# A transformer block with a learned key selector: index weights and index key projected by one 72-column operand

### Which function is being tuned?

```python
# h: [1, 256, 1024]; w_in: [1024, 3*1024 + 512 + 64 + 8]
proj = jnp.einsum('bsd,de->bse', h, w_in)
qa, ka, va, qi, ki, wi, qb, kb, vb, qc, kc, vc = jnp.split(proj, offsets, axis=-1)
# qi: 8 index heads of 64; ki: one index key of 64; wi: one weight for each of the 8 index heads
...
rel = jnp.einsum('bthe,bse->bhts', qib, ki).astype(jnp.float32)
score = jnp.einsum('bth,bhts->bts', wib.astype(jnp.float32), jax.nn.relu(rel)) * idx_scale
score = jnp.where(kpos[None, None, :] <= tpos[None, :, None], score, -jnp.inf)
_, sel = lax.top_k(score, topk)
```

### What does the change do?

The index key and the index weights are projected together: one stationary operand of 72 columns (64 of the key, 8 of the weights) against the 256 tokens, 24 products, no key columns twice. The products of 8 columns are gone. The key comes out in partitions 0 to 63 and is copied to partitions 64 to 127 by a transfer in SBUF, issued by SyncE in its row of weight loads, behind that of chunk 6. The index weights come out as 8 rows with the tokens along the free axis; they are parked in an unused part of `pT`, turned by two TensorE transposes behind chunk 3, and copied to `wi` by VectorE. `relevance` waits for the transfer instead of ScalarE's copy.

```diff
--- before.py
+++ after.py
@@ -217,6 +217,8 @@
         gulo_ready = sem("gulo_ready")
         d_done = sem("d_done")
         x_ready = sem("x_ready")
+        ki_low = sem("ki_low")
+        ki_both = sem("ki_both")
         proj_done = sem("proj_done")
         proj_act = sem("proj_act")
         proj_dve = sem("proj_dve")
@@ -301,6 +303,8 @@
         ACC_L = NF + MID + NF
 
         NB = 3
+        KW = HD + H_I
+        wiT = pT[HD:KW, 0, 0:2, :].rearrange("p a h -> p (a h)")
         GROUPS = [H_A * HD, H_B * HD, H_C * HD]
         NN = 4 * TT
 
@@ -363,6 +367,10 @@
                             sp.wait_ge(split_done[m % NSLOT], turn(l, U_IN + m // NSLOT) + 1)
                     fill(n % NSLOT, turn(l, U_IN + n // NSLOT), chunk_cols(raw[n % NSLOT], w),
                          v_in[:, bass.ds(k_in, KT), col:col + w], waited=n in (QA - 1, QA))
+                    if n == 6:
+
+                        sp.wait_ge(ki_low, l + 1)
+                        sp.dma_start(kiT[HD:2 * HD, :], kiT[0:HD, :]).then_inc(ki_both, 16)
                 for n, (k0, nk) in enumerate(OUT_CHUNKS):
                     fill(n % NSLOT, turn(l, U_OUT + n // NSLOT),
                          raw[n % NSLOT][:, 0:nk * D].rearrange("p (k n) -> p k n", k=nk), v_out[:, bass.ds(l * KT + k0, nk), :])
@@ -489,8 +497,7 @@
                 if CHUNKS[n][0] == "ki":
                     r = chunk_cols(raw[slot])
                     w = chunk_cols(whi[slot])
-                    pieces = [(w[:, :, 0:HD], r[:, :, 0:HD]), (w[:, :, HD:2 * HD], r[:, :, 0:HD]),
-                              (w[:, :, P:P + H_I], r[:, :, HD:HD + H_I])]
+                    pieces = [(w[:, :, 0:KW], r[:, :, 0:KW])]
                 split_hi(slot, turn(l, U_IN + n // NSLOT), pieces)
 
             def evacuate(l, n):
@@ -504,8 +511,8 @@
                 if kind == "qi":
                     last = act.activation(qk1[:, 2 * part:2 * part + 2, :], both, ACT.Copy)
                 elif kind == "ki":
-                    act.activation(kiT[:, :], bank[:, 0:S], ACT.Copy)
-                    last = act.activation(wi[:, :, :], bank[:, S:S + TT * H_I].rearrange("p (t h) -> p t h", t=TT), ACT.Copy)
+                    act.activation(kiT[0:HD, :], bank[0:HD, 0:S], ACT.Copy).then_inc(ki_low, 1)
+                    last = act.activation(wiT, bank[HD:KW, 0:S], ACT.Copy)
                 elif kind in ("qb", "kb"):
                     last = act.activation((qbT if kind == "qb" else kbT)[:, :, :], both, ACT.Copy)
                 else:
@@ -838,8 +845,7 @@
                 pieces = None
                 if CHUNKS[n][0] == "ki":
                     r, w, v = chunk_cols(raw[slot]), chunk_cols(whi[slot]), chunk_cols(wlo[slot])
-                    pieces = [(v[:, :, 0:HD], r[:, :, 0:HD], w[:, :, 0:HD]), (v[:, :, HD:2 * HD], r[:, :, 0:HD], w[:, :, HD:2 * HD]),
-                              (v[:, :, P:P + H_I], r[:, :, HD:HD + H_I], w[:, :, P:P + H_I])]
+                    pieces = [(v[:, :, 0:KW], r[:, :, 0:KW], w[:, :, 0:KW])]
                 split_lo(slot, turn(l, U_IN + n // NSLOT), pieces)
 
             def head_norm(l, n):
@@ -991,6 +997,8 @@
                     if n == 4:
                         off = (AHEAD + 2 * NF) * CT
                         read_modc(MODC_PRE + nth(l, MODC_L, 3), modc[:, off:off + 2 * CT], PVB[:, 0:2 * CT])
+                        dve.tensor_copy(wi[:, :, :], PVB[:, 8:8 + TT * H_I].rearrange("p (t h) -> p t h", t=TT))
+                        dve.drain()
                     if n == 4:
                         weigh(l, 0)
                         take_top(0, TOPK // 16)
@@ -1210,7 +1218,9 @@
                         for k in range(KT):
                             last = three(bank[:, t * CW:(t + 1) * CW], hhi[:, k, tok], hlo[:, k, tok], wh[:, k, :], wl[:, k, :], k == 0, k == KT - 1)
                 else:
-                    for ct in range(1 if kind == "ki" else 2):
+                    for ct in range(2):
+                        if kind == "ki":
+                            continue
                         if n == 0:
                             last = by_high(l, 1, bank[:, ct * S:(ct + 1) * S], wh[:, :, ct * P:(ct + 1) * P], wl[:, :, ct * P:(ct + 1) * P])
                             continue
@@ -1218,11 +1228,8 @@
                             cut = slice(ct * P, (ct + 1) * P)
                             last = three(bank[:, ct * S:(ct + 1) * S], wh[:, k, cut], wl[:, k, cut], hhi[:, k, :], hlo[:, k, :], k == 0, k == KT - 1)
                     if kind == "ki":
-                        for t in range(TT):
-                            tok = slice(t * P, (t + 1) * P)
-                            for k in range(KT):
-                                last = three(bank[:, S + t * H_I:S + (t + 1) * H_I], hhi[:, k, tok], hlo[:, k, tok],
-                                             wh[:, k, P:P + H_I], wl[:, k, P:P + H_I], k == 0, k == KT - 1)
+                        for k in range(KT):
+                            last = three(bank[0:KW, 0:S], wh[:, k, 0:KW], wl[:, k, 0:KW], hhi[:, k, :], hlo[:, k, :], k == 0, k == KT - 1)
                 last.then_inc(proj_done, 1)
 
             def sum_squares(l, n):
@@ -1254,7 +1261,7 @@
 
             def relevance(l, j):
                 if j == 0:
-                    pe.wait_ge(proj_act, nth(l, NC - len(NORMED), 3))
+                    pe.wait_ge(ki_both, (l + 1) * 16)
                 t = 0 if j == 0 else 1
                 tok = slice(t * P, (t + 1) * P)
                 heads = {0: range(8), 1: range(4), 2: range(4, 8)}[j]
@@ -1357,6 +1364,9 @@
                     if n == 3:
 
                         pe.wait_ge(gate_read, nth(l, NB, 2))
+                        pe.wait_ge(proj_act, nth(l, NC - len(NORMED), 3))
+                        for t in range(TT):
+                            pe.transpose(PVB[:, 8 + t * H_I:8 + (t + 1) * H_I], wiT[:, t * P:(t + 1) * P], ident[HD:KW, HD:KW])
                         for m in range(2):
                             last = sum_ada(nth(l, ACC_L, ACC_PRE + NF + m + 1), [m], PVB, m * CT)
                         last.then_inc(modc_done, 1)
```

### What does the profiler show before the change?

How to read it: one execution, slowest core, us unless ns; L and a number is a source line. 1 busy time by engine, 2 the same in 40 slices (tenths; PEclk the granted TensorE clock), 3 DMA queues, 4 the chain that set the end, 5 groups by cost and what they waited for, 6 DMA issues and landing times.

```text
span 1221.3 us, 20469 instructions
## 1 busy us (share of the span) xinstructions
PE 1163.4 (95%) x7948; PEld 1070.2 (88%) x7948; DVE 873.8 (72%) x1304; ACT 530.8 (43%) x685; POOL 64.4 (5%) x79
## 2 busy tenths in 40 slices
PE   6899999999998889999989999999999978999998
PEld 6899999989897779999979999998989866999996
DVE  7687888876864786667678887888687577655445
ACT  2244333443566454333453344335256555334432
POOL 2011100100000000000001011100000000000000
PEclk9999999988999889999988999999899978999999
DMA  9788899934510647777756988894633044765561
GB/s 305 247 293 299 302 311 320 319 121 146 166 59 18 234 136 241 249 253 247 250 196 209 329 302 297 298 351 151 204 122 103 6 163 155 246 195 164 169 210 69
DMA packets 160209, 258.24 MB, mean 211 GB/s; under 512 B 8333, under 2 KB 127117, under 8 KB 160159
## 3 DMA queue, kind: packets, MB, share of 16 engines
q1 hardware_dynamic: 140579, 182.12, 45.3%
q0 software_dynamic: 19584, 75.50, 18.4%
HBM read 256.56 MB, written 1.05 MB: 211 GB/s over the span
## 4 chain that ended last, share of the span: by engine, by line
PE 85%; DVE 6%; ACT 5%; DVEq 1%; DMA 1%; issue 1%; ACTq 0%; POOL 0%; POOLq 0%
PE bank L1071 18%; PE bank L1072 18%; PE bank L1073 18%; PE bank L1129 7%; PE bank L1130 7%; PE bank L1133 7%; PE bank L1089 2%; PE bank L1330 1%; DVE wlo L726 1%; PE bank L1249 1%; ACT hhi L465 1%; DMA ada<-in_w_ada_dram 1%; PE bank L1098 1%; ACT whi L423 1%; PE bank L1234 1%
## 5 line engine op out<-in xcount | busy, mean ns | idle before, releaser
L423 ACT ACTIVATE whi<-raw 128x2048 fp32r<-128x2048 f32 (+3 forms) x178 | 323.0, 1818 | 39.8 <-DMA raw<-in_w_gate_dram 11.9
L726 DVE TENSOR_TENSOR wlo<-raw,whi 128x2048 fp32r<-128x2048 f32 (+3 forms) x134 | 283.3, 2144 | 41.9 <-ACT whi L423 40.8
L1071 PE MATMUL bank<-hhi,whi 128*128 128x256 f32 x1008 | 289.9, 288 | 0.0
L1072 PE MATMUL bank<-hlo,whi 128*128 128x256 f32 x1008 | 287.6, 285 | 0.0
L1073 PE MATMUL bank<-hhi,wlo 128*128 128x256 f32 x1008 | 287.5, 285 | 0.0
L1071 PEld LDWEIGHTS bank<-hhi,whi 128*128 128x128 f32 x1008 | 196.2, 195 | 2.3 <-issue 1.8
L1072 PEld LDWEIGHTS bank<-hlo,whi 128*128 128x128 f32 x1008 | 196.0, 194 | 0.5 <-issue 0.5
L1073 PEld LDWEIGHTS bank<-hhi,wlo 128*128 128x128 f32 x1008 | 195.9, 194 | 0.0
L471 ACT ACTIVATE eb<-bank 128x512 f32<-128x512 f32 x44 | 26.3, 597 | 367.0 <-PE bank L1133 367.0
L684 DVE SCALAR_TENSOR_TENSOR room<-ada,cT,room 128x512 f32 (+3 forms) x266 | 170.1, 639 | 20.2
L1129 PE MATMUL bank<-hhi,whi 128*128 128x256 f32 x736 | 184.4, 287 | 0.0
(11 more groups left out here) (184 smaller groups left out, 1417.3 us busy)
## 6 DMA issues: line engine op xcount, KB each, us to landing
ada<-in_w_ada_dram POOLq DMA_DIRECT2D x68, 1024.0 KB, 5.8
raw<-in_w_gate_dram SPq DMA_DIRECT2D x44, 1024.0 KB, 5.6
raw<-in_w_up_dram SPq DMA_DIRECT2D x44, 1024.0 KB, 7.0
raw<-in_w_down_dram SPq DMA_DIRECT2D x44, 1024.0 KB, 6.5
raw<-in_w_in_dram SPq DMA_DIRECT2D x28, 1024.0 KB, 5.4
raw<-in_w_out_dram SPq DMA_DIRECT2D x8, 512.0 KB, 3.3
raw<-in_w_out_dram SPq DMA_DIRECT2D x4, 1024.0 KB, 4.8
LG<-in_b_ada_dram SPq DMA_DIRECT2D x6, 512.0 KB, 8.3
```

Source lines behind the costliest of these rows:

```text
L423: last = act.activation(dst, src, ACT.Copy)
L726: last = dve.tensor_tensor(dst, src, hi.bitcast(F32), ALU.subtract)
L1071: pe.matmul(ps, l_hi, r_hi, start=first, stop=False)
L1072: pe.matmul(ps, l_hi, r_lo, start=False, stop=False)
```

### How fast was the old version?

| | |
|---|---|
| median of 3 runs | 1221.44 us (1220.31 to 1224.39) |
| the profiled execution: its own time, its span | 1223.01 us, 1221.3 us |
| mean granted TensorE clock | 0.964 of full |
| busy: TensorE, VectorE, ScalarE, GpSimd | 1163.4 us (95%), 873.8 (72%), 530.8 (43%), 64.4 (5%) |
| the chain that ended last | TensorE 85%, VectorE 6%, ScalarE 5% |
| the copy of the index key out of PSUM (128x256), one | 0.383 us |
| a 1 MB load of `w_in`, from issue to landing, median | 5.4 us |
| read from HBM over the span | 211 GB/s |

### What was expected?

TensorE, busy back to back, was taken to bound the start of each mixing stage until VectorE's sum is due; 5.69 + 2.69 us, limited by that wait to 7.05 us per layer, twice gives 14.1 us: 1207.4 us, range 1203 to 1213.

### What happened to the run time?

Change in run time: -0.49%.

| | before | after |
|---|---|---|
| median of 12 executions each | 1222.98 us (1220.18 to 1228.46) | 1219.09 us (1210.43 to 1223.96) |
| ratio after/before | | 0.9951 (95% interval 0.9928 to 0.9974) |
| the profiled execution: its own time, its span | 1223.01 us, 1221.3 us | 1210.57 us, 1208.9 us |
| mean granted TensorE clock of it | 0.964 | 0.960 |

The kernel is faster by 0.49%, which is 6.0 us by the ratio (3.2 to 8.8 us by its interval; the medians themselves lie 3.9 us apart), where 14.1 us were forecast. The profiled execution is one of the fastest of the changed kernel and shows about twice that, so one trace doesn't stand for the median here.

A forecast was written before the change was run, and what follows sets the result against it.

The forecast's parts named there:

- the 48 products of 8 columns: Narrow products in each layer's mixing stage, 274.61 to 280.30; removing them was to take 5.69 us from TensorE's stream.
- the clock fall they bring: Half clock in the chunk after the narrow products: 8.45 us instead of 5.76, 2.69 us more per layer.
- waiting for VectorE's weighted sum: TensorE could reach the ada sums at 280.37, but VectorE's sum ends at 281.68, leaving 7.05 us per layer.
- the transposes and the transfer of the key rows hide: Two transposes fit in the 1.3 us wait; key rows land near 281, before relevance, even behind a 1 MB load.
- I expect no fall without the narrow products: Next chunk after the key stays at full clock, so TensorE reaches the ada sums 8.38 us earlier per layer.
- the gain should last to the end of the layer: Behind the sums and relevance, splits and loads follow TensorE's progress and move along, keeping 7.05 us per layer.
- if the clock still falls: Case of a clock fall despite the removal: gain near 8 to 10 us, 1212 us; no separate chance given.

### Why was the prediction wrong?

**What held.** The prediction said that the 48 products of 8 columns, which the change takes out, took 5.7 us per layer on TensorE, which bounds the stage; that the clock fall they bring costs the next chunk 2.7 us more; that about 1.3 us of this goes to waiting for VectorE's weighted sum, which doesn't move; and that the transposes and the transfer of the key rows hide. In the first layer of the first trace the chunk after the key ran at full clock in 5.8 us instead of 8.45. TensorE then waited for VectorE as foreseen, with the two transposes and the first sum inside the 1.3 us and 0.47 us left idle. The first product of the next chunk, behind the sums and relevance, came 7.35 us earlier, where 7.05 were forecast for the sums. The transfer landed after 1.9 us. With the narrow products left out of the kernel before and the key computed as before, the kernel took 1216.29 us (ratio 0.9937, 0.9905 to 0.9970), as the whole change does within the intervals (0.9951, 0.9928 to 0.9974). So the 72-column operand, the transposes and the transfer cost nothing that these runs can tell from zero, with some 4 us of room. The total of the forecast is rounded up by 0.1 us (1221.44 less 14.1 is 1207.3), which changes nothing.

**The step that failed.** "I expect no fall without the narrow products", and with it "the gain should last to the end of the layer". No fall came at the place of the removed products, but the forecast put all others at nothing. The gain of 7 us is there where the sums and relevance end, and then the clock falls again elsewhere. In four traces of the changed kernel, 5 of 8 layers had a new half-clock stretch just behind the sums and the first relevance, which made the stretch up to the third relevance 20.4 to 21.0 us instead of 19.5. Three of 8, against 1 of 6 before, had a half-clock stretch of 24 to 27 us in the tail of the attention, which made the tail 84.3 to 84.6 instead of 80.7 us. The mean granted clock over all timed executions went down, from 0.961 to 0.958, although two falls of 6.8 us each had been taken out of each execution; part of that lies in the opening of the kernel, ahead of all changed code, where all four traces of the changed kernel and one of three of the kernel before had 10.2 to 13.6 us at half clock. The prediction had the case "if the clock still falls" at 8 to 10 us of gain; by the ratio the gain was 6.0 us (3.2 to 8.8).

**The main cause of the missing gain is the stretch of light work with a wait that the change laid bare in TensorE's stream: filled, the kernel gained 15.1 us; left as it was, 6.0.** Before, the two sums of the modulation (the ada sums) stood behind a chunk slowed by the clock, and the sum of VectorE that they need had been done for 7 us (281.68 against 288.75). Now TensorE arrives early, does two small transposes and four products of one column, waits 0.47 us, does four more and then relevance: 3.0 us of light work (276.60 to 279.60) in place of 2.0 (288.75 to 290.72 before). With 8 useless products of 256 columns in that place, which take 1 us and leave no wait, the kernel took 1209.95 us, 0.9877 of the kernel before beside it (0.9828 to 0.9926): 15.1 us less, beside 14.1 forecast, with a mean clock of 0.967. All five of its executions took 1211.83 us or less, as 4 of 24 did without the filler. None of its four traced layers had a fall behind relevance, which 5 of 8 had without it.

**How much of that the traces account for.** The traced mixing stages took 191.1 us per layer before (mean of 6), 186.8 after (8) and 183.8 with the filler (4), so the gain of the two layers is 8.6 us and 14.6 us. The new fall behind relevance explains the smaller part of the 6.0 us between the two: 1.5 us in the stretch up to the third relevance, and up to 1 us more just ahead of it in three of the eight layers. The tail accounts for 2.8 us and the stretch ahead of relevance for 2.6 us, most of it from half-clock stretches around the start of the stage, which lie ahead of the filler. That these stayed away may be luck of a few traces or an effect of the filler further on; no run tells them apart. The 8.6 us are also more than the 6.0 us of the ratio: the four traced executions of the changed kernel took 1214.3 us in the mean, less than its medians of 1219.09 and 1215.77 us.

**What the parts are worth.** With the narrow products replaced by products of 256 columns that take about the same 0.12 us each, the kernel took 1217.24 us, 0.9952 of the kernel before (0.9916 to 0.9987), with a mean clock of 0.9685. So the fall behind the narrow products is worth 5.9 us by itself (1.6 to 10.3), and 5.4 were forecast (2 x 2.7). The change removes 11.4 us of TensorE time besides (2 x 5.7), of which 2.6 us were forecast to go into the wait. Next to this kernel the changed one shows no gain from them (0.9951 of the kernel before), until the wait was filled.

**A fall without a gap.** In the 3.4 us ahead of the fall in the kernel before TensorE was busy all the time (3.40 of 3.40 us in the window 276.00 to 279.40), with products of 8 columns, and then the granted clock was 0.51. The Trainium skill, "TensorE: Matmul & The Clock Gate", section "Why this matters for your kernels", advises against idle gaps of TensorE between bursts of matmuls. Keeping to that advice would not have kept the clock up here, as there was no gap before this fall; in the kernel after, the wait ahead of the new fall was 0.47 to 0.50 us.

The low clock also differs between executions of one kernel: the kernel before spent 10.2 us of its opening at half clock in one of three traces and none in the other two, and the changed kernel had the long tail fall in 3 of 8 layers with the same instructions. The same page says in its section "What's actually happening" that the number of matmuls run at the low clock at the start of a kernel varies between runs of the same kernel. The traces agree in the opening, and show it later in the kernel too.

**What stays open.** Why the long fall of the tail stayed away with the filler is not shown. It was seen in 1 of 6 traced layers before, 1 of 2 with the wide products, 3 of 8 after and 0 of 4 with the filler; these are few. The kernel with the filler has only five timed executions, two of them traced, and its interval just clears that of the changed kernel (0.9828 to 0.9926 against 0.9928 to 0.9974). That its five times lie within 1209.2 to 1211.8 us, where the changed kernel alone spreads over 1210.0 to 1225.9 us, speaks for a real difference. The filler took away the wait and put heavy products among the light ones at once, so which of the two counts was not tried. Nothing was tried on the tail itself. The opening of the kernel, ahead of all changed code, took 57.2 to 61.4 us over the traces and explains part of the spread of every kernel; it took 57.2 to 59.5 us where it held a half-clock stretch and 60.2 to 61.4 where it held none, and why is not shown.

### What carries over to other kernels?

Where TensorE bounds a stage, price a removal twice: the time of the products, and what the clock does at the place where TensorE will now arrive early. If it meets light work and a wait there, look for falls behind it in several traces, not one, and look where in the kernel they lie before a mean clock is read as an effect of the change. Here a product with 8 moving columns cost nearly as much as one with 256, and the row of them was followed by a half-clock stretch; merging them into a product that is streamed anyway brought 6.0 us, and filling the wait that appeared brought 9 us more by the ratios.

### What did the hardware show that was not expected?

- A product of 8 moving columns with a full stationary operand cost 0.11 us in a row (275.20, 275.31, 275.42 in the kernel before), one of 256 columns 0.12 us. The clock fell from 2.4 to 1.2 GHz at 279.4, while TensorE had not been idle since the first of these products at 274.61.
- Adding 1 us of full-width products per layer made the kernel faster, from medians of 1219.09 and 1215.77 us (two comparisons) to 1209.95 us.
- The same program's half-clock stretches differ from execution to execution: the tail of the mixing stage took 80.7 us or 84.3 to 84.8 us, with nothing between. The stretch from the start of the stage to the first relevance was 2 to 3 us longer where 10.2 us at half clock stood around that start instead of 3.4.
